# Attention values beside scores for two query tiles at a time, delta levels as quarter products, gate sigmoids ahead of the weight copies

**Trace summary.** The page is one execution under the profiler, slowest core; times in us unless marked ns, Lnnn a source line. Parts: engine busy times, 40 slices in busy tenths (PEclk is TensorE's granted clock), DMA queues, the critical chain, the costliest instruction groups (busy, mean ns, idle before and its releaser), DMA issues. The chain is left out here.

```text
span 3589.9 us, 45541 instructions
## 1 busy us (share of the span) xinstructions
PE 3396.3 (95%) x17928; PEld 2814.6 (78%) x17928; DVE 1473.3 (41%) x2240; ACT 1022.7 (28%) x1740; POOL 1350.2 (38%) x1166
## 2 busy tenths in 40 slices
PE   6999999989999999989999999999899999999998
PEld 5777777767888888878778788788678877777877
DVE  4333333343444444446743323333454134444433
ACT  3333333432333343330131111111213034342221
POOL 4221212224333333333543333333342455554543
PEclk9999999999999999999999999999899999999999
DMA  2010000002111111121311111111232111111222
GB/s 104 24 33 28 30 30 30 30 24 87 50 39 26 39 27 39 27 89 64 134 57 47 47 47 47 47 47 47 88 103 59 47 50 40 50 46 47 62 84 77
DMA packets 104177, 187.72 MB, mean 52 GB/s; under 512 B 32328, under 2 KB 64712, under 8 KB 101328
## 3 DMA queue, kind: packets, MB, share of 16 engines
q1 hardware_dynamic: 104016, 185.48, 16.4%
HBM read 158.33 MB, written 27.12 MB: 52 GB/s over the span
## 5 line engine op out<-in xcount | busy, mean ns | idle before, releaser
L303 PE MATMUL DP<-XH,WH 128*128 128x512 f32 x2592 | 842.3, 406 | 35.1 <-POOL WL L251 23.4
L249 POOL CAST WH<-WRAW 128x1024 fp32r<-128x1024 f32 (+2 forms) x258 | 266.7, 1034 | 1564.5 <-issue 949.2
L303 PE MATMUL DP<-XL,WH 128*128 128x512 f32 x2592 | 804.1, 391 | 0.0
L303 PE MATMUL DP<-XH,WL 128*128 128x512 f32 x2592 | 802.0, 391 | 0.0
L251 POOL TENSOR_TENSOR WL<-WRAW,WH 128x1024 fp32r<-128x1024 f32 (+2 forms) x258 | 588.3, 2280 | 20.7
L303 PEld LDWEIGHTS DP<-XH,WH 128*128 128x128 f32 x2592 | 459.1, 189 | 144.1 <-issue 50.4
L303 PEld LDWEIGHTS DP<-XL,WH 128*128 128x128 f32 x2592 | 488.2, 188 | 105.7
L303 PEld LDWEIGHTS DP<-XH,WL 128*128 128x128 f32 x2592 | 487.6, 188 | 106.0
L873 DVE SCALAR_TENSOR_TENSOR SS<-B,RQ,SBI 128x256 f32<-128x256 f32 (+2 forms) x192 | 74.5, 430 | 312.2 <-PE B L570 312.2
L721 ACT ACTIVATE PP<-SS,NM 128x256 f32<-128x256 f32 (+2 forms) x192 | 88.5, 462 | 257.3 <-DVE NM L880 257.3
L380 DVE TENSOR_TENSOR XR<-XR,B 128x1024 f32<-128x1024 f32 x88 | 106.5, 1219 | 101.6 <-PE B L360 101.6
(11 more groups left out here) (477 smaller groups left out, 5203.6 us busy)
## 6 DMA issues: line engine op xcount, KB each, us to landing
WRAW<-in_w_up SPq DMA_DIRECT2D x44, 512.0 KB, 3.6
WRAW<-in_w_attn SPq DMA_DIRECT2D x36, 512.0 KB, 3.6
WRAW<-in_w_down SPq DMA_DIRECT2D x22, 512.0 KB, 3.6
XR<-in_x SPq DMA_DIRECT2D x8, 1024.0 KB, 8.5
WRAW<-in_w_dn SPq DMA_DIRECT2D x16, 512.0 KB, 3.9
aa_dram<-AA SPq DMA_DIRECT2D x12, 512.0 KB
YY<-yy_dram SPq DMA_DIRECT2D x12, 512.0 KB, 4.0
WRAW<-in_w_lrux SPq DMA_DIRECT2D x10, 512.0 KB, 3.5
```

Of the source, the lines that this page charges most:

```text
L249: pool.tensor_copy(WH[b.slot][:, 0:b.kt, :], WRAW[b.slot][:, 0:b.kt, :]).then_inc(w_hi, 1)
L303: mm = pe.matmul(DP[b.slot][:, half * H:half * H + H], w[b.slot][:, k, :], x[:, k, half * H:half * H + H], start=one, stop=end)
```

**Old kernel.**

- time, median of 3 runs: 3588.67 us (3586.21 to 3589.49)
- time of the profiled execution: 3591.72 us
- its span: 3589.9 us
- TensorE busy: 3396.3 us, 95%
- VectorE, ScalarE, GpSimd busy: 1473.3, 1022.7, 1350.2 us
- granted TensorE clock, mean: 0.977
- L600, products of the values: 640 instructions, 86.8 us busy
- L1473 and L1499, 128x128 products of the levels: 704 + 704 instructions, 98.3 + 86.9 us busy
- L1486, turns of the levels: 448 instructions, 66.2 us busy

**Computes.**

```python
def dilated_window_attention(q, k, v, slopes, dilation, radius):
    ...
    scores = jnp.einsum('bdhnqe,bdhnke->bdhnqk', qs, kw) * (dh ** -0.5)
    scores = scores - slopes[:, None, None, None] * (rel * dilation).astype(jnp.float32)
    scores = jnp.where(valid, scores, NEG_INF)
    m = jnp.max(scores, axis=-1, keepdims=True)
    lse = m + jnp.log(jnp.sum(jnp.exp(scores - m), axis=-1, keepdims=True))
    o = jnp.einsum('bdhnqk,bdhnke->bdhnqe', jnp.exp(scores - lse), vw)
    ...

def gated_delta_rule_chunked(q, k, v, g, beta):
    ...
    a_low = jnp.where(strict, jnp.einsum('nhcid,nhcjd->nhcij', kb, k) * decay, 0.0)
    tmat = lax.linalg.triangular_solve(eye + a_low, jnp.broadcast_to(eye, a_low.shape),
                                       left_side=True, lower=True, unit_diagonal=True)
    ...

    wts = jax.nn.softmax(jnp.stack(lses), axis=0)
    o_b = jnp.einsum('gbsh,gbshe->bshe', wts, jnp.stack(outs))
    ...
    mixed = jax.nn.sigmoid(gate_a) * y_a + jax.nn.sigmoid(gate_b) * y_b
```

**Change tried.**

- `scores` of two tiles and `values` of the two tiles before them are issued in one step in six; turns follow in steps 3 and 5 of the six. VectorE and ScalarE take their work in pairs of tiles in the same way, and `inverse_roots` comes after all eight tiles.
- The values are held as `VN` (128 columns, both heads side by side) in place of `VZ` (a zero-padded copy for each head). A product then has 64 output columns, written to one half of the partitions, and two output areas alternate.
- The levels below the last one compute only the two diagonal 64x64 quarters, each as a product of its own. `turn_y` becomes products of quarters with the identity, at all levels, and the copy behind it has 256 columns in place of 512.
- ScalarE computes `sigmoid(4)` and `sigmoid(5)` before the copies of the group weights (`SWH`) and not after them.

```diff
                 chunks = value_chunks(i % NG, t)
-                for h in range(2):
-                    for c, (v, _) in enumerate(chunks):
-                        n = h * len(chunks) + c
-                        mm = pe.matmul(PVP, VZ[:, v, h, :], PTS[t % 2][:, n, :], start=(n == 0),
-                                       stop=(n == 2 * len(chunks) - 1))
+                for c, (v, _) in enumerate(chunks):
+                    for h in range(2):
+                        r = slice(64 * h, 64 * h + 64)
+                        mm = pe.matmul(PVP[t % 2][r, :], VN[:, v, r], PTS[t % 2][:, h * len(chunks) + c, :], start=(c == 0),
+                                       stop=(c == len(chunks) - 1))
...
-                if j % 3 == 0:
-                    scores(i, j // 3)
-                if j % 3 == 1 and j > 1:
-                    values(i, j // 3 - 1)
-                if j == 1 and i:
-                    values(i - 1, NT - 1)
-                if j % 3 == 2:
-                    turn(i, j // 3)
+                q = j // 6
+                if j % 6 == 0:
+                    for t in (2 * q, 2 * q + 1):
+                        scores(i, t)
+                    for t in (NT - 2, NT - 1) if q == 0 else (2 * q - 2, 2 * q - 1):
+                        if i or q:
+                            values(i if q else i - 1, t)
+                if j % 6 in (3, 5):
+                    turn(i, 2 * q + j % 6 // 5)
...
+            sigmoid(4)
+            sigmoid(5)
             for g in range(NG):
                 act.wait_ge(st_w, g + 1)
                 act.activation(SWH[g][:, :], STM[g][:, :], ACT.Copy).then_inc(st_exp, 1)
-            sigmoid(4)
-            sigmoid(5)
             sigmoid(6)
...
-                dve.wait_ge(s_ready, u + 1)
+                dve.wait_ge(s_ready, u // 2 * 2 + 2)
...
-                            mm = pe.matmul(PT_U[e][:, o:o + 64].rearrange("p (m b) -> p m b", b=2 << l),
-                                           aa(n)[:, d, h, :], part(YY[v][e][:, d, h, :], l, 1 - d),
-                                           start=True, stop=True)
+                            for g in range(2):
+                                r = half(g)
+                                mm = pe.matmul(PT_U[e][r, o:o + 64].rearrange("p (m b) -> p m b", b=2 << l),
+                                               aa(n)[r, d, h, r], part(YY[v][e][r, d, h, :], l, 1 - d),
+                                               start=True, stop=True)
...
-                        o = P * (2 * d + h)
-                        tr = pe.transpose(PT_X[e][:, o:o + P], YY[v][e][:, d, h, :], IDENT)
+                        o = 64 * (2 * d + h)
+                        for g in range(2):
+                            r = half(g)
+                            tr = pe.matmul(PT_X[e][r, o:o + 64], YY[v][e][r, d, h, r], IDENT[r, r], start=True, stop=True)
...
-                        c = half(d) if l == NL - 1 else slice(0, P)
-                        mm = pe.matmul(PT_U[e][c, o:o + 64], XX[e][c, d, h, c], PM[e][c, d, h, :],
-                                       start=True, stop=True)
+                        for g in (d,) if l == NL - 1 else range(2):
+                            c = half(g)
+                            mm = pe.matmul(PT_U[e][c, o:o + 64], XC[e][c, d, h, :] if l else XX[e][c, d, h, c],
+                                           PM[e][c, d, h, :], start=True, stop=True)
...
-                act.activation(XX[e][:, :, :, :].rearrange("p d h n -> p (d h n)"), PT_X[e], ACT.Copy).then_inc(
+                act.activation(XC[e][:, :, :, :].rearrange("p d h n -> p (d h n)"), PT_X[e][:, 0:256], ACT.Copy).then_inc(
```

More of the change, by code:

```diff
@@ L471, in program @@
         VR, ASQ = at("VR", S0 + 8, [P, T]), at("ASQ", S0 + 12, [P, T])
-        VZ = at("VZ", S0 + 16, [P, 10, 2, P])
+        VN = at("VN", S0 + 16, [P, 10, P])
         SS = [at(f"SS{i}", S0 + 26 + 2 * i, [P, 2, 256]) for i in range(2)]
@@ L483, in program @@
         BANK = [x[:, i * H:i * H + H] for x in (DP[0], DP[1], B45, B67) for i in range(2)]
-        SPS, PTP, PVP, SUMS = BANK[4:6], BANK[6], BANK[7][:, 0:P], BANK[7][:, 256:256 + 4 * NT]
+        SPS, PTP, PVP, SUMS = BANK[4:6], BANK[6], [BANK[7][:, P * v:P * v + P] for v in range(2)], BANK[7][:, 256:256 + 4 * NT]
         bias_in = once("bias_in")
@@ L589, in values @@
                 pe.wait_ge(pt_evac, u + 1)
-                if u:
-                    pe.wait_ge(pv_evac, u)
+                if u >= 2:
+                    pe.wait_ge(pv_evac, u // 2 * 2)
                 if t == 0:
                     pe.wait_ge(vn_ready, i + 1)
-                if t == 6 and i < NIT - 1:
-                    pe.wait_ge(art_ready, i + 2)
                 chunks = value_chunks(i % NG, t)
-                for h in range(2):
-                    for c, (v, _) in enumerate(chunks):
-                        n = h * len(chunks) + c
-                        mm = pe.matmul(PVP, VZ[:, v, h, :], PTS[t % 2][:, n, :], start=(n == 0),
-                                       stop=(n == 2 * len(chunks) - 1))
+                for c, (v, _) in enumerate(chunks):
[3 more added lines that the diff above has]
+                                       stop=(c == len(chunks) - 1))
                 mm.then_inc(pv_ready, 1)
@@ L614, in square_sums @@
                 if i:
-                    pe.wait_ge(pv_evac, NT * (i - 1) + (3, 6)[pos])
+                    pe.wait_ge(pv_evac, NT * (i - 1) + (2, 6)[pos])
                     pe.wait_ge(art_ready, i)
@@ L695, in hook @@
                     if j == 25:
-                        values(NIT - 1, NT - 1)
+                        for t in (NT - 2, NT - 1):
+                            values(NIT - 1, t)
                     if 26 <= j < 32:
@@ L748, in spread_v @@
                 act.wait_ge(vt_ready, i + 1)
-                turned = DP[b.slot][:, :].rearrange("p (c h n) -> p c h n", h=2, n=64)
                 whole = NT if g else NT - 1
[L751 to L756, removed]
+                cp = act.activation(VN[:, 0:whole, :].rearrange("p c n -> p (c n)"), DP[b.slot][:, 0:P * whole], ACT.Copy)
+                if g == 0:
+                    act.activation(VN[0:64, 8, :], DP[b.slot][0:64, P * whole:T], ACT.Copy)
+                    cp = act.activation(VN[64:128, 9, :], DP[b.slot][64:128, P * whole:T], ACT.Copy)
                 cp.then_inc(vn_ready, 1)
@@ L799, in attn_act @@
                 exponential(i - 1, 0)
+                exponential(i - 1, 1)
+                spread_v(i - 1)
                 evacuate(i - 1, 0)
-                spread_v(i - 1)
-                exponential(i - 1, 1)
                 evacuate(i - 1, 1)
                 exponential(i - 1, 2)
+                exponential(i - 1, 3)
                 if more:
@@ L809, in attn_act @@
                 evacuate(i - 1, 2)
-                for t in (3, 4):
-                    exponential(i - 1, t)
-                    evacuate(i - 1, t)
+                evacuate(i - 1, 3)
+                exponential(i - 1, 4)
                 exponential(i - 1, 5)
+                evacuate(i - 1, 4)
                 if more:
@@ L819, in attn_act @@
                 exponential(i - 1, 6)
+                exponential(i - 1, 7)
                 if more:
@@ L822, in attn_act @@
                 evacuate(i - 1, 6)
-                exponential(i - 1, 7)
                 evacuate(i - 1, 7)
@@ L860, in attn_dve @@
             dve.wait_ge(nt_used, KD)
-            dve.memset(VZ[:, :, :, :], 0.0)
+            dve.memset(VN[:, :, :], 0.0)
             def maximum(i, t):
                 p, g, u = i // NG, i % NG, NT * i + t
-                dve.wait_ge(s_ready, u + 1)
+                dve.wait_ge(s_ready, u // 2 * 2 + 2)
                 if t == 0:
@@ L883, in collect @@
             def collect(i, t):
-                dve.wait_ge(pv_ready, NT * i + t + 1)
-                dve.tensor_copy(att_tokens(i % NG, t)(OG[i % NG][:, i // NG, :]), PVP).then_inc(pv_evac, 1)
+                dve.wait_ge(pv_ready, (NT * i + t) // 2 * 2 + 2)
+                dve.tensor_copy(att_tokens(i % NG, t)(OG[i % NG][:, i // NG, :]), PVP[t % 2]).then_inc(pv_evac, 1)
             def inverse_roots(i):
@@ L905, in attn_dve @@
             for i in range(1, NIT + 1):
[L906 to L913, removed]
+                for q in range(NT // 2):
+                    for t in (2 * q, 2 * q + 1):
+                        maximum(i - 1, t)
+                    for t in (NT - 2, NT - 1) if q == 0 else (2 * q - 2, 2 * q - 1):
+                        if i > 1 or q:
+                            collect(i - 1 if q else i - 2, t)
                 if i < NIT:
+                    inverse_roots(i)
                     scale_k(i)
-            collect(NIT - 1, NT - 1)
+            for t in (NT - 2, NT - 1):
+                collect(NIT - 1, t)
             dve.wait_ge(st_evac, 6)
@@ L1113, in program @@
         XX = [at(f"XX{e}", S0 + 34 + 2 * e, [P, 2, 2, P]) for e in range(2)]
```

(1 more changed line is left out.)

**Predicted.** TensorE, busy 95% of the span, was taken to bound the kernel. Savings of 22 + 8 + 7 + 10 = 47 us, less 3 for new waits, gave 44 us: 3,545 us expected, range 3,515 to 3,575.

**Outcome.** Run time went down by 2.7%.

The changed kernel takes 3490.14 us, median of 4 runs (3483.28 to 3501.96), against 3588.83 us before: 98.7 us less, ratio 0.973 with a 95% interval of 0.9701 to 0.9758. The four runs differ in the mean granted TensorE clock, 0.974 to 0.979.

What follows compares the result with a forecast made beforehand.

Steps and rivals of the forecast that it cites:

- Half columns, 22 us: Attention values: 640 instructions of half the columns, at 58 ns instead of 101 ns each, give 28 us, counted as 22.
- Fewer changes between small and dense products, 8 us: Attention stage on TensorE: switching less often between small products and dense projection products gives about 8 us more.
- New waits on the exponentials, 3 us: Attention stage: new waits on the exponentials of a tile pair take 3 us off the saving.
- Gates, 7 us: Gate stage: earlier sigmoids remove most of TensorE's 11.7 us idle, until the weights are wanted a few products later: 7 us.
- Delta, TensorE's own work, 31 us: Delta levels: quarter products save 48 us over 1,408 instructions, turns as quarter instructions cost 17 us; 31 us remain.
- Delta, what is kept of it, 10 us of 31: Delta levels: the copy chain for YY gets no shorter, so most of the saving becomes waiting; 10 us counted.
- The way to slower: Late first two-tile chain (2 us in 48 pairs), low clock after YY waits, half columns saving nothing: about 3,605 us; slower 0.06.

**Why the prediction was right or wrong.**

The forecast was 3,545 us, 44 us less than before, with a range of 3,515 to 3,575. Measured were 3490.14 us, 98.7 us less. Direction and places were right, but the time fell 25 us below the range. Two steps failed above all: what fewer changes between small and dense products give (8 us forecast, 28 measured), and what the delta levels give (10 us forecast, 34 measured), where both the work saved and the share of it that is kept were put too low. The gate's term was too small as well, and the term for new waits had the wrong sign. **The main cause of the measured outcome is that small TensorE products became cheaper and were gathered into fewer blocks on an engine that was busy 95% of the time: the attention stage fell from 649.2 to 593.6 us by cheaper and fewer blocks, the delta stage from 687.8 to 655.4 us by cheaper ones.** The gate stage fell from 57.0 to 43.5 us, since TensorE no longer waits 11.7 us for a sigmoid behind the weight copies.

In what follows, a dense pair is the two instructions of one product of a dense projection, and a stage's times are of the profiled execution.

**Half columns, 22 us: right in size, by luck, and not by themselves.** By the start-to-start times, the value products fell from 64.2 to 42.1 us. The forecast took one price for every instruction, whatever block it stands in. The blocks show two terms. A half-column block takes 0.37, 0.59 and 1.02 us for four, eight and sixteen instructions: 55 ns each and some 0.15 us once a block. A full block takes 0.37, 0.82 and 1.81 us: 112 ns each and nothing added once a block. In the blocks of one tile the 0.15 us eat much of the gain, and 14.8 us are left; only in the blocks of two tiles do the half columns save 30.3 us against full ones in the same place. With half columns alone, one tile at a time, the kernel took 3596.73 us against 3591.66 us, and its attention stage was 1.8 us shorter: of the 14.8 us the dense products around the blocks took 12.0 back, as TensorE needs 0.55 us in place of 0.46 for the last dense pair ahead of a block with half the columns. The Trainium skill, "TensorEngine Tiling (Array Packing)", section "Tiling Modes", says that changing the tiling mode drains TensorE; the trace agrees: ahead of full transposes the pair stays at 0.46 us, ahead of scores (64 rows) and half-column values it takes 0.55. Moved behind the scores, which pay this entry anyway, still one tile at a time, half-column values made the stage 9.5 us shorter, after 7.7 us of new waits.

**Fewer changes between small and dense products, 8 us: mis-sized.** The dense products of the stage fell from 438.8 to 422.7 us. Besides, the scores fell from 53.2 to 43.4 us, which the forecast left out: scores of two tiles in a row take 1.07 us where one tile took 0.64. The turns fell by 2.3 us. Together 28 us. Pairing alone, with full value products, shortened the stage by 30.0 us (the kernel took 3568.89 us), and the two parts together by 55.6, not 31.8. The forecast added the two as if each gave the same without the other. Of the 23.8 us that only the two together give, 15.5 are in the value blocks, which pay their 0.15 us half as often, and 9.1 in the dense products, where the 96 entries straight into a half-column block are down to one (other pieces take 0.8 back).

**New waits on the exponentials, 3 us: wrong sign.** Pairing took away the 6.8 us of waits for them; 0.8 us of idle time without a releaser are left. With two score tiles at the start of six steps, the first turn comes three steps later and the second five, where each came two steps behind its scores before, so ScalarE has more time before the turns, not less.

**Gates, 7 us: mis-sized, 13.5 measured; 13.7 with this part alone.** TensorE had waited 11.7 us for the gate's sigmoid, and the forecast expected part of that to come back as a wait for the group weights a few products later. The weights were ready before the old wait ended, at 778.7 us. ScalarE in the kernel before:

```profile
775.15 1.06 ACT L843 ACTIVATE SWH<-STM 8x1024 fp32r<-8x1024 f32 x1 [1.28 <-DVE STM L943]
776.22 1.28 ACT L791 ACT_TABLE_LOAD   x1
777.51 1.94 ACT L791 ACTIVATE GB<-DP 128x1024 f32<-128x1024 f32 x2
```

The end of the wait is a table load and the sigmoid itself. VectorE finished the first group's low weights at 773.97 us (started 772.76, 1.21 us long). Without the wait they are wanted six steps after its start at 766.95 us, at 775.2. In the changed kernel they were finished at 715.62 us and wanted at 716.62. So no new wait replaced the old one. Another 1.5 us came from the clock: the six steps behind the wait took 9.8 us before (778.68 to 788.45, granted clock 0.84), where their 18 dense pairs at 0.46 us make 8.3.

**Delta, TensorE's own work, 31 us: mis-sized, about 60.** The forecast priced a quarter instruction at 39 ns, from sixteen in 0.62 us. A longer row is cheaper by the piece: 32 in a row take 0.98 us, 31 ns each, so the second sixteen add only 0.36 us. So the products give 88 x (1.76 - 0.98) = 69 us and not 48, and the turns cost 56 x 0.15 = 8 us and not 17. TensorE's busy time between the first and the last level fell by 62.9 us (578.0 to 515.1).

**Delta, what is kept of it, 10 us of 31: the step that failed was how much of the saving turns into waiting for the chain of copies** (the matrices go to DRAM, GpSimd inverts their blocks, and the result YY comes back). From the first level to the last the stage fell by 34.1 us, over half of the 62.9 and not a third, and 28.8 us became idle time, mostly waits for YY (43.0 to 68.7 us). The copies take as long as before: from the issue of the third one to the first block that uses it, 24.4 us (1007.02 to 1031.44) and then 24.4 (930.94 to 955.30). SyncE's issues in the kernel after:

```profile
927.26 0.38 SPq L1229 DMA_DIRECT2D YY<-yy_dram  x1
930.94 0.38 SPq L1217 DMA_DIRECT2D aa_dram<-AA  x1
...
951.30 0.38 SPq L1229 DMA_DIRECT2D YY<-yy_dram  x1
```

But TensorE's work sets when each link starts. Over the four head pairs 8.3 us came from the first level up to the first YY, 11.2 us between the first and the third YY, where the second load of YY waits for a product of the scan (it was issued 4.8 to 5.5 us after the blocks' copy before, 2.4 to 3.7 us now, 2.2 for the first load, which waits for that copy alone) and the third copy for the turn at the end of the second group, and 14.7 us behind the third YY, where nothing waits for copies any more. With one product of each level put back to full size in the first groups alone, the kernel took 3506.48 us and the levels 10.5 us more, for 16.5 us more work. The copy started 1.8 us later in each head pair, 7.1 us in all; 2.5 us more lie in the copy itself, whose length also varies in the kernel before, and 0.9 us is left for the blocks behind its start. One profile each doesn't settle whether the 2.5 us belong to these blocks. Idle time also brought the low clock, as forecast: the block behind a wait of 8.16 us ran at a granted clock of 0.50. But a block of quarters loses 0.8 us by it where a block of full products lost 1.7 (3.67 against 1.95 us); the turns behind it lose 0.8 in both kernels.

**The way to slower.** The forecast named 3,605 us for it, but its own terms, 2 us in each of 48 pairs and 2 us in 12 groups against the 25 us of the savings that it leaves, come to about 3,684 us. The first chain of two tiles did not come too late, as the waits for the exponentials show. The low clock did follow the waits for YY of over 1 us, 10 of 11 after, but also 8 of 8 before, so it was hardly a new cost.

The sum in the profiled execution is 55.6 + 13.5 + 32.4 + 6.9 elsewhere = 108.4 us, of which the 2.8 us ahead of the first scores come with a granted clock of 1.00 in place of 0.96 in code that the change barely touches; the median gain of 98.7 is smaller, since the other three runs of the changed kernel are 3.7 to 18.7 us longer than the profiled one, at clocks down to 0.974. What sets the clock in one run and not in the next stays open.

**What to carry to other kernels.**

Price a small TensorE block together with its neighbours: the time from the last dense product before it to the first behind it, not its own rows. A product with fewer rows or columns pays where it stands beside others that leave the full mode anyway, and with many in a row; take its price from two rows of different length, so that what each costs and what a row costs once come apart. Where an asynchronous chain follows, split the saving at the point where the chain starts: here what lay ahead of it was kept, and most of what lay between start and arrival turned into waiting.

**What the runs showed of the hardware that was not expected.**

- Dense pairs of 128x512 take 0.46 us among their like, 0.54 to 0.55 ahead of a block in another shape (64 rows or 64 columns), and 0.58 behind half-column blocks against 0.55 behind full small ones.
- A block of full 128x128 value instructions takes 0.37 us for four, 0.82 for eight and 1.81 for sixteen, 112 ns for each further one. Half-column ones take 0.37, 0.59 and 1.02 us, 55 ns for each further one. So a block of four gains nothing from half columns. A block of eight full ones takes 0.82 us behind a dense pair and 0.91 behind scores (64 rows); half-column ones take 0.59 in both places.
- Quarter instructions reach 31 ns each over 32, less than a third of the 110 ns of full ones. A pair of turns, 8 transposes before and 32 quarter instructions after, still takes 0.15 us longer.
- Nearly equal waits for YY differ in what follows: after one of 2.00 us in the changed kernel the first block of quarters took 1.15 us, after one of 2.07 us in the kernel with full first products in the first groups 1.96 us. Why is open.
